# First weight unit issued from ScalarE's queue; first norm's weights applied behind the transposition

## The diff under test

The gains of the first norm are no longer spread by PE. They are loaded transposed, one value per partition and group k, together with the gains that `gT` held before, as one table of 128 x 2 x 8 (64 bytes per partition) from SP's third place. `scale` of layer 0 then multiplies by the root alone (a tensor_scalar), the transposed tile is multiplied by the gain while it is split, and since the gain differs with k, each of the four instructions per token tile on ACT and on DVE becomes four of 128 columns. Unit 0 is issued from ACT's queue ahead of everything else on ACT. DVE waits for the table before its first root, ACT before its first half of unit 0.

```diff
-            sp.dma_start(gain[0:1, :], gains[0:1, :]).then_inc(in_gain0, 16)
-            sp.dma_start(raw[:, 0, 0:UNIT // 2], stream[0, :, 0:UNIT // 2]).then_inc(first_in, 16)
-            sp.dma_start(raw[:, 0, UNIT // 2:UNIT], stream[0, :, UNIT // 2:UNIT]).then_inc(landed[0], 16)
+            sp.dma_start(gT[:, :, :], gain_t).then_inc(in_gT, 16)
             load_unit(sp, 1)
...
-            pool.dma_start(gT[:, :], gain_t).then_inc(in_small, 16)
...
                 for half in range(2):
                     act.wait_ge(hnT_ps, 4 * i + 2 * t + half + 1)
+                    if i == 0:
+                        for kk in range(4):
+                            k = 4 * half + kk
+                            ins = copy(xT_hi[:, k, t * P:(t + 1) * P], ps[:, 2 * t + half, kk * P:(kk + 1) * P], gT[:, 0, k:k + 1])
+                        ins.then_inc(hnT_hi, 1)
+                        continue
...
             def norm_first():

+                act.dma_start(raw[:, 0, 0:UNIT // 2], stream[0, :, 0:UNIT // 2]).then_inc(first_in, 16)
+                act.dma_start(raw[:, 0, UNIT // 2:UNIT], stream[0, :, UNIT // 2:UNIT]).then_inc(landed[0], 16)
                 act.wait_ge(in_x0, 16)
                 squares(0, 0)
+                act.wait_ge(in_gT, 16)
                 act.wait_ge(first_in, 16)
...
-                if i == 0:
-                    dve.wait_ge(gain_ps, 1)
-                else:
+                if i:
                     dve.wait_ge(in_gain, 16 * i)
                 for half in range(2):
                     c = slice(half * 512, (half + 1) * 512)
-                    g = gain[:, c] if i else ps[:, 4 + half, :]
-                    nc.vector.scalar_tensor_tensor(out=hn[:, t, c], in0=h[:, t, c], scalar=rs[:, t:t + 1], in1=g,
-                                                   op0=ALU.mult, op1=ALU.mult).then_inc(hn_done, 1)
+                    if i == 0:
+                        nc.vector.tensor_scalar(hn[:, t, c], h[:, t, c], rs[:, t:t + 1], None, ALU.mult).then_inc(hn_done, 1)
+                    else:
+                        nc.vector.scalar_tensor_tensor(out=hn[:, t, c], in0=h[:, t, c], scalar=rs[:, t:t + 1], in1=gain[:, c],
+                                                       op0=ALU.mult, op1=ALU.mult).then_inc(hn_done, 1)
...
                 for half in halves:
                     dve.wait_ge(hnT_hi, 4 * i + 2 * t + half + 1)
+                    if i == 0:
+                        for kk in range(4):
+                            k, c = 4 * half + kk, slice(t * P, (t + 1) * P)
+                            ins = nc.vector.scalar_tensor_tensor(out=xT_lo[:, k, c], in0=ps[:, 2 * t + half, kk * P:(kk + 1) * P],
+                                                                 scalar=gT[:, 0, k:k + 1], in1=xT_hi[:, k, c].bitcast(F32),
+                                                                 op0=ALU.mult, op1=ALU.subtract)
+                        ins.then_inc(hnT_lo, 1)
+                        continue
...
             def norm_first():

+                dve.wait_ge(in_gT, 16)
                 rms(0, 0)
...
-                    dve.wait_ge(in_small, 64)
-                    nc.vector.tensor_tensor(rt[:, :, :], rt[:, :, :], gT[:, :].unsqueeze(2).to_broadcast([P, KT, 8]),
+                    dve.wait_ge(in_small, 48)
+                    nc.vector.tensor_tensor(rt[:, :, :], rt[:, :, :], gT[:, 1, :].unsqueeze(2).to_broadcast([P, KT, 8]),
...
-            pe.wait_ge(pool_chain, 1)
-            pe.wait_ge(in_gain0, 16)
-            for half in range(2):
-                last = nc.tensor.matmul(ps[:, 4 + half, :], zT[0:1, 0:P], gain[0:1, half * 512:(half + 1) * 512], start=True, stop=True)
-            last.then_inc(gain_ps, 1)
             pe.wait_ge(in_ident, 16)
             norm(0, 0)
...
-    gain_t = a["ffn_norm"][1].reshape(KT, P).T
+    gain_t = np.stack([a["mix_norm"][0], a["ffn_norm"][1]]).reshape(2, KT, P).transpose(2, 0, 1)
```

More of the change, by code:

```diff
@@ L172, in build @@
         over_i = sb("over_i", [P, 4], I32)
-        gT = sb("gT", [P, KT])
+        gT = sb("gT", [P, 2, KT])
         rt = sb("rt", [P, KT, 8])
@@ L250, in build @@
         sel = small[:, 140:148]
-        in_x0, in_x1, in_gain0, in_ident, in_cst, in_mask, in_small, in_gain, in_wz = (
-            sem(n) for n in ("in_x0", "in_x1", "in_gain0", "in_ident", "in_cst", "in_mask", "in_small", "in_gain", "in_wz"))
+        in_x0, in_x1, in_gT, in_ident, in_cst, in_mask, in_small, in_gain, in_wz = (
+            sem(n) for n in ("in_x0", "in_x1", "in_gT", "in_ident", "in_cst", "in_mask", "in_small", "in_gain", "in_wz"))
         first_in, first_hi, first_lo = sem("first_in"), sem("first_hi"), sem("first_lo")
-        gain_ps = sem("gain_ps")
         landed = [sem(f"landed{i}") for i in range(RAW)]
```

## The program it belongs to

```python
def rmsnorm(x, g):
    xf = x.astype(jnp.float32)
    y = xf * lax.rsqrt(jnp.mean(xf * xf, axis=-1, keepdims=True) + EPS)
    return (y * g.astype(jnp.float32)).astype(x.dtype)

    h = x
    for i in range(DEPTH):
        hn = rmsnorm(h, mix_norm[i])
        ...
        proj = hn @ w_in
```

## Where the time went without the edit

| | before |
|---|---|
| median of 3 runs | 1439.99 us |
| profiled execution, own time | 1438.8 us |
| its span | 1437.0 us |
| PE busy | 1408.1 us (98%) |
| DVE busy | 1146.1 us (80%) |
| ACT busy | 944.4 us (66%) |
| POOL busy | 81.6 us (6%) |

### One profiled run, no edit

The page is one execution under the profiler, slowest core; times in us unless marked ns, Lnnn a source line. Parts: engine busy times, 40 slices in busy tenths (PEclk is TensorE's granted clock), DMA queues, the critical chain, the costliest instruction groups (busy, mean ns, idle before and its releaser), DMA issues.

```text
span 1437.0 us, 18478 instructions
## 1 busy us (share of the span) xinstructions
PE 1408.1 (98%) x6940; PEld 1165.6 (81%) x6941; DVE 1146.1 (80%) x1059; ACT 944.4 (66%) x880; POOL 81.6 (6%) x63
## 2 busy tenths in 40 slices
PE   8999999999999999999999999999999999999996
PEld 6888788877888788888888888888888888888885
DVE  5756645456667898998998989889899899898997
ACT  4643543444635677777777777777777777777775
POOL 1130000001031000000000000000000000000200
PEclk9999999999998999999999999999999999999999
DMA  8434555553333899999999999999999999999992
GB/s 332 172 118 156 198 190 190 182 201 115 147 118 141 305 370 378 379 384 376 374 389 390 361 387 385 368 372 388 385 373 385 386 365 387 391 362 385 420 387 102
DMA packets 63121, 438.18 MB, mean 305 GB/s; under 512 B 7168, under 2 KB 7314, under 8 KB 11843
## 3 DMA queue, kind: packets, MB, share of 16 engines
q1 hardware_dynamic: 59042, 423.27, 77.2%
q0 software_dynamic: 4000, 13.83, 2.5%
HBM read 430.77 MB, written 6.29 MB: 304 GB/s over the span
## 4 chain that ended last, share of the span: by engine, by line
PE 92%; DVE 4%; ACT 2%; issue 2%; DMA 0%; DVEq 0%; SPq 0%; ACTq 0%
PE ps L1761 49%; PE ps L1785 25%; PE ps L1497 4%; PE ps L1598 3%; PE ps L1512 2%; PE ps L1777 2%; PE ps L1474 2%; DVE w_lo L327 1%; ACT w_hi L322 1%; PE ps L1588 1%; PE ps L1821 0%; PE ps L1904 0%; PE ps L1455 0%; PE ps L1973 0%; PE ps L1486 0%
## 5 line engine op out<-in xcount | busy, mean ns | idle before, releaser
L327 DVE TENSOR_TENSOR w_lo<-raw,w_hi 128x2048 fp32r<-128x2048 f32 x399 | 918.0, 2303 | 183.5 <-ACT w_hi L322 182.2
L322 ACT ACTIVATE w_hi<-raw 128x2048 fp32r<-128x2048 f32 x399 | 763.8, 1915 | 212.3 <-PE ps L1785 109.2
L1761 PE MATMUL ps<-w_hi,xT_hi 128*128 128x512 f32 x1040 | 411.3, 395 | 2.1 <-DVE act_x L1135 1.3
L1761 PE MATMUL ps<-w_lo,xT_hi 128*128 128x512 f32 x1040 | 405.5, 390 | 0.0
L1761 PE MATMUL ps<-w_hi,xT_lo 128*128 128x512 f32 x1040 | 404.8, 389 | 0.0
L1761 PEld LDWEIGHTS ps<-w_hi,xT_hi 128*128 128x128 f32 x1040 | 195.4, 188 | 41.6 <-issue 1.7
L1761 PEld LDWEIGHTS ps<-w_lo,xT_hi 128*128 128x128 f32 x1040 | 195.2, 188 | 41.7
L1761 PEld LDWEIGHTS ps<-w_hi,xT_lo 128*128 128x128 f32 x1040 | 195.5, 188 | 38.8
L1785 PE MATMUL ps<-w_hi,aT_hi 128*128 128x512 f32 x524 | 206.0, 393 | 0.0
L1785 PE MATMUL ps<-w_lo,aT_hi 128*128 128x512 f32 x524 | 204.4, 390 | 0.0
L1785 PE MATMUL ps<-w_hi,aT_lo 128*128 128x512 f32 x524 | 203.9, 389 | 0.0
(11 more groups left out here) (299 smaller groups left out, 1119.7 us busy)
## 6 DMA issues: line engine op xcount, KB each, us to landing
raw<-in_stream SPq DMA_DIRECT2D x400, 1024.0 KB, 7.2
outs<-work POOLq DMA_DIRECT2D x7, 512.0 KB, 9.5
gain<-in_gains POOLq DMA_DIRECT2D x4, 512.0 KB, 5.4
h<-in_x SPq DMA_DIRECT2D x2, 512.0 KB, 6.7
raw<-in_stream SPq DMA_DIRECT2D x2, 512.0 KB, 6.7
tokens<-big POOLq DMA_DIRECT2D x2, 512.0 KB, 3.5
out<-work SPq DMA_DIRECT2D x4, 256.0 KB, 2.8
cst<-in_consts SPq DMA_DIRECT2D x1, 581.0 KB, 10.9
```

Source lines behind the costliest of these rows:

```text
L322: nc.scalar.activation(home(n, 0), raw[:, n % RAW, :], ACT.Copy).then_inc(hi_done, 1)
L327: nc.vector.tensor_tensor(home(n, 1), raw[:, n % RAW, :], home(n, 0).bitcast(F32), ALU.subtract).then_inc(lo_done, 1)
L1761: last = nc.tensor.matmul(ps[:, 4 + s, :], (xT_hi, xT_lo)[xp][:, k, x * P:(x + 1) * P], w((n + half), wp, kk * 512, (kk + 1) * 512), start ...
```

## On the chip

The kernel needs nearly the same time, 0.15% more.

The changed kernel takes 1442.20 us (median of 22 runs, 1440.2 to 1443.04); the kernel before, beside it on the same chips, takes 1439.93 us (median of 22, 1437.81 to 1441.3). The ratio is 1.0015 with a 95% interval of 1.0009 to 1.0021: slower by 2.3 us. The forecast was +1.1 us. The profiled execution took 1440.4 us, with a span of 1438.6 us (before: 1438.8 and 1437.0).

The account below looks back on a forecast made before the run. PE's own work was taken to bound 92% of the span, with the opening counted to tile 1's first matmul: 6.4 + 16.06 = 22.46 against 21.33 us, +1.1, so 1441.1 us; range 1439.2 to 1442.9.

Parts of the forecast that it names:

- M: Moment when DVE may begin its first root: 5.67 us before, forecast 6.4, set by the squares or the table's landing.
- T: Start of PE's first matmul of token tile 1: 21.33 us before, forecast M + 16.06 = 22.46.
- The broadcast goes, but only a part of its 1.2 us arrives: Opening, at unchanged M: 0.74 us reaches DVE's first split, 0.1 us tile 1's `scale`, and T ends +0.4 us.
- M = 6.4: DVE's first root: x lands at 5.0 to 5.1 us sharing with unit 0, the table at about 6.4.
- the upper bound: Landing of tile 0 of x: 2.2 us later, if unit 0's first half goes ahead of it in full.
- `scale` at 0.68 us: DVE's tensor_scalar of 128x512: 0.68 us taken from the trace's slope; the skill's figures gave 0.42.
- The splits: Four instructions for one on the transposed tile: ACT 1.16 us, DVE 1.15, +1.01 us per step on the path.
- An earlier unit 0 is worth nothing itself: ACT's start: `w_hi` and `w_lo` were ready before `xT_lo`, so landing unit 0 earlier gains nothing.
- rival 1: No collision at the opening loads: M stays 5.67, T +0.4 us, 1440.4 us; chance 0.24.
- GpSimd's queue and PE's clock: One load less on GpSimd stays hidden behind PE; PE's later clock rise costs nothing more if equally delayed.
- rival 3: Table lands behind unit 0 at the opening: M 8.34, T 24.4, +3.1 us, 1443.1 us; chance 0.14.
- rival 2: Faster: M 5.67 or less and tensor_scalar at 0.42 us, T -0.1 to -0.6 us, down to 1439.4; chance 0.12.

Follow-up runs that it names:

- queue_only: Kernel before, with only unit 0's two halves issued from ACT's queue ahead of the squares, gains as they were: 1441.30 us against 1439.23.
- gains_only: Changed kernel with unit 0 issued from SP again, behind the table; gains still applied behind the transposition: 1441.09 us against 1439.23 for the kernel before.
- gains_act_order: gains_only with ACT splitting the first half of transposed tile 0 ahead of unit 0's second half: 1440.32 us against 1439.73 for the kernel before.
- whole_splits: Changed kernel with splits back to one instruction per half and the first norm's gains left out: 1439.94 us against 1439.33 for the kernel before.
- tile1_spread: gains_act_order with token tile 1 treated as before the change, its gains spread by a 512 KB DMA: 1440.07 us against 1439.33 for the kernel before.
- issue_later: Changed kernel with a one-element copy ahead of ACT's two issues, meant to hold them behind the table load: 1442.42 us against 1439.23 for the kernel before.
- table_first: Changed kernel with the gain table issued first on SP, ahead of tile 0 of x: 1442.95 us against 1439.23 for the kernel before.
- table_second: Changed kernel with table and identity exchanged on SP (x, table, identity): 1441.33 us against 1439.73 for the kernel before.
- held_table_second: table_second with ACT's two issues held by a semaphore until ScalarE's table load and a one-element copy are done: 1444.38 us against 1439.73 for the kernel before.

## Looking back

### Why the prediction was right, and where it was not

The direction held and the time lay in the range; the size was half of what was measured (+1.1 against +2.27 us). The range was kept in part by luck: with M as measured and `scale` as forecast, T would be 24.22, +2.9 us, at the range's upper end.

**T as the moment to watch** held. Over the ten kernels, T less 21.33 against the difference of the medians reads: changed 2.30 and 2.27, queue_only 2.05 and 2.07, gains_only 1.28 and 1.86, gains_act_order 0.74 and 0.59, whole_splits 0.55 and 0.61, tile1_spread 0.52 and 0.74, issue_later 2.59 and 3.19, table_first 3.71 and 3.72, table_second 1.80 and 1.60, held_table_second 5.16 and 4.65. Single profiles and medians agree within 0.6 us.

**The broadcast goes, but only a part of its 1.2 us arrives** held in kind: T hangs on M, and 2.49 us of lateness in M gave 2.30 in T. The rest of the change thus gave 0.19 us back, where the sum had it cost 0.40.

**M = 6.4** is the step that failed. Measured: 8.16, and two terms in it were too small. The larger is x. It was to land at 5.0 to 5.1 and landed at 6.3, so that the squares alone would have set M at about 7.7, which table_second bears out (7.65). "Shared evenly" was right, as the even packet counts show, but 0.8 us doesn't follow from it: when two loads of 512 KB begin together and share evenly, both end with the last byte, so x ends about where the upper bound had it, 2.2 us late. The smaller is the table, at 8.14 us, 1.7 us beyond the value taken; over the squares it added the last 0.5 us. I took it to be "a small load directly behind x". Behind x it had the identity's 128 pieces and its own 128 still to come between unit 0's, and a single row in its place landed at 6.76 (queue_only). So it is the many pieces that were mis-sized, and not any small load behind a large one.

**`scale` at 0.68 us** failed the other way: 0.50 us on the chain, 484 ns as a group. By the Trainium skill ("VectorE: DVE Perf Modes", the perf-mode tier table) the estimate was 0.42 us; the measurement stands nearer to that than to the slope of the rows. The tensor_scalar in SBUF takes less than the instruction that it replaced, 484 against 744 ns for the same 512 columns. It gave back about 0.4 us of T, so two errors of opposite sign met. With both put right the sum is T = 8.16 + 16.06 - 2 x 0.18 = 23.86, against 23.63.

**The splits** were sized well (1.15 and 1.12 us on the chain against 1.16 and 1.15), and that they are on the path is shown by whole_splits: without them T is 1.75 us lower at the same late table. I had reckoned +1.01 us behind tile 1's `scale` and 0.6 us in DVE's list, 1.6 us together.

**An earlier unit 0 is worth nothing itself** held only while M was late. gains_only shows the other side: with M on time, the second half of unit 0 is what ACT waits for, and rival 1's +0.4 us (x served first, unit 0 as before) comes out at +1.28 in T. With ACT's list as it stands the two parts of the change need each other, as without the early unit 0 the root has no use for coming early, and the early unit 0 makes the root late through the DMA engines. gains_act_order gets 0.54 us of this back by the order on ACT alone.

**GpSimd's queue and PE's clock** cost nothing, as said. The router let DVE on at 24.7 us instead of 26.88. The granted clock is 1.00 throughout. The matmuls reached 0.40 us each at 17.5 us, as before at 17.7, so the rise did not come as long after PE's start as it had (3.5 us against 5.6), and PE was waiting for DVE both times when it mattered. This was not sure: in issue_later they reached it at 19.8, 5.6 us after the start, and T rose by 0.17 us beyond what M gives.

The likeliest case was thus wrong in its details: what happened is the forecast's sharing at its full price, with half a microsecond of rival 3 (the table behind unit 0) and nearly rival 2's `scale` on top, and the chances of 0.50 for the middle and 0.14 for rival 3 did not see that they could be combined.

### What to carry to other kernels

At a start, write down every load with its issue time, its queue, and the number and size of its pieces. Two loads under way on two queues shared by the packet in these traces, so each of two equal loads ends about when both are done, and larger pieces take more of the bytes. A load moved to another queue therefore costs what is under way beside it, and everything behind that on its queue. Before taking a wait away, ask what lands or ends at the same moment; here a load, PE's broadcast and ACT's copies met within 0.02 us, so no one of them had anything to give. And splitting one instruction into four that hand over together adds on each engine of the hand-over chain: 1.0 us here for 128x512 on two engines, the gain operand included.

### What the runs showed of the hardware that was not expected

- Two queues with loads under way moved the same number of packets: 89 and 89 from 3 to 5 us in the changed kernel, 92 and 87 from 4 to 6 us in table_first. With pieces of 8 KB against 4 KB (held_table_second, 6 to 9 us) it was 105 against 95 packets and 0.66 against 0.36 MB. The Trainium skill ("DMA: Bandwidth & Descriptors", Queues, rings and completion order) has each DMA engine take turns between queues by packets, and these counts agree with it. How many pieces go in one turn they don't tell.
- What such turns cost a load: 512 KB of x took 3.5 to 3.9 us from issue to landing alone, 5.4 to 5.6 us when unit 0 was issued in the same moment, 3.8 us when x was issued 0.37 us before unit 0, and 6.93 us when it was issued 0.43 us behind it. The table's 8 KB in 128 pieces took 2.6 us when issued first, 3.4 to 3.6 us behind x alone, and 6.5 us with unit 0 beside it; the gain row's 4 KB in one piece took 5.12 us in the same place.
- A head start of 0.4 us at the issue was worth more than that at the engines: in issue_later x had them to itself up to 3 us, and in table_first unit 0 had 0.43 MB in before x had begun in earnest. How this comes about was not tried.
- Two queues together moved more at the start. Windows, columns as in the earlier trace rows, the first 8 us of the kernel before and of the changed one:

```profile
0.00:8.00 8.00, 3.21 (x4) 1.17 (x5) 1.50 (x9) 2.62 (x5) 0.54 (x6) 1.00 0.69 193
```

```profile
0.00:8.00 8.00, 0.00 (x0) 0.01 (x1) 0.02 (x1) 2.62 (x5) 0.55 (x6) 1.00 0.75 255
```

  255 against 193 GB/s, that is 0.5 MB more in 8 us, at nearly the same busy share. Not all of it is the second queue's doing, since gains_only, on one queue, moved 232 GB/s in these 8 us. In the window 3 to 5 us, with both queues under way, it was 365 against 231 GB/s before and 225 in gains_only. It was of no use here, as x and the table, which were wanted first, came later for it.
- ScalarE's queue issued DMAs while its table load was still running (1.10 us, the load from 0.72 to 2.00 in issue_later), so an instruction ahead of a DMA issue did not hold it back; with a semaphore between (held_table_second) the issue came at 2.25 us, behind the load.
